# Down projection of a streaming-encoder block: a fourth group of seven products in the first chunk pair, and no plain blocks between its groups

## Chip, core and metric

One core of one Trainium2 chip runs the whole block. The metric is device microseconds of an execution; the time of the kernel before is the median of three runs. The profile is of one execution. PE is the matmul engine (TensorE), DVE is VectorE, ACT is ScalarE, SP issues the weight loads.

## The reference, cut to the part that is changed

The last step of the layer is a gated channel mixer on 256 tokens, D_MODEL = 2048, D_FF = 5632:

```python
h = rmsnorm(x, g_ffn_pre[l])
u = causal_dwconv(h @ w_up[l], ffn_conv_w[l])
gate, val = jnp.split(u, 2, axis=-1)
x = x + rmsnorm((jax.nn.silu(gate) * val) @ w_down[l], g_ffn_post[l])
```

The change concerns the product with `w_down` (5632 x 2048) alone, called the down projection below. All is float32.

## The kernel before

**Accuracy by halves.** Every float32 operand of a matmul is split into a high half (a rounded copy, made by ACT) and a low half (the rest, a subtraction on DVE). A product of two operands is three matmuls: high x high, high x low, low x high.

**Blocks.** `w_down` comes in 88 blocks (c, i): column chunk c of four (512 columns each), 256 rows i of 22. A plain block (`down_multiply`) is 2 row tiles x 2 token tiles x 3 = 12 matmuls into the banks `C_bank(c, t)`; chunks c and c + 2 use the same banks. SP loads each block (512 KB) into one of four `raw` slots once the slot's last reader on DVE is through. ACT writes the high half into `w_hi[n % 4]` when unit n - 4 is through PE, DVE the low half into `w_lo[n % 4]`, and PE waits for `lo_ready` of its unit. A unit is one such step of PE, in one order n = 0, 1, ... that all engines follow; `unit` holds the numbers.

**Groups of seven products** (`seven(p, f)`). The chunks are taken in two pairs, p = 0 (chunks 0 and 1) and p = 1 (2 and 3). For the row blocks 2f and 2f + 1 the four block products of a pair (2 x 2 halves of rows and columns against 2 x 2 halves of tokens and rows) are computed with seven products instead of eight, Strassen's way in Winograd's form. A product is 2 x 3 = 6 matmuls. On the weights' side DVE makes four differences (`difference`, into `B_sum` and `w_sum`); the third waits for a slot (`block_done`) before it writes the one for Q7. On the activations' side `left_sums(f)` makes five sums on DVE (`whole` and `S_sum`), `left_hi(f)` on ACT and `left_lo(f)` on DVE split them into `S_hi`, `S_lo`. They are made once and serve both pairs. Three products gather in the banks Q1, Q5, Q6, Q7 over all groups of a pair, `fold(p)` combines these at the end, and `add(c)` adds the result to the chunk's banks. Between the products of a group stand four plain blocks s1, s4, s7, s9 (the list `INNER`), so that a group is 11 units: Q1, s1, Q5, Q7, s4, Q6, C(1,0), s7, C(0,0), s9, C(0,1).

**Order of the first pair.** `PRE` (12 plain blocks), three groups with two plain blocks (`BETWEEN`) after the first and after the second, `POST` (four plain blocks of chunk 1). While `PRE` runs, the last chunk of the up projection (j = 10) is still being finished by `gate_done` and `value_done`: evacuation, moves by SP (16 small transfers a half), turn on DVE (`up_turn`), three taps, Silu, product and split of the activation. These are attached to steps i of `PRE` on ACT and DVE.

**From pair to pair.** When chunk 0 is complete, DVE adds the fold (`add(0)`), ACT squares the chunk's two banks for the norm (`down_squares(0)`), DVE multiplies them by the gain into `y_down` (`down_out(0)`), and then PE may overwrite the banks: it waits for `down_y` ahead of `PRE[1]`. The same goes for chunk 1 ahead of the second unit of the second pair's first group.

**The engines' queues run in program order.** What is written ahead of a low half on DVE delays it.

Of the kernel before, what the change touches and what calls it, by code (L numbers as in the profile page):

```python
# [20 lines left out]
AHEAD = 1  # L21
# [3 lines left out]
PLAIN = 1  # L25
QUADS = (3, 4)


def build_block_kernel(nc, x, mem, g_mix_pre, w_in, w_gate, b_gate, conv_w, w_conv_out,
# [50 lines left out]
    with ExitStack() as ctx:  # L80
# [232 lines left out]
        def value_block(j, b):  # L313
            return value_conv[:, bass.ds(BPC * j + b, 1), :].rearrange("p a t -> p (a t)")

        PRE = ([(0, i) for i in range(6, 18)], [(2, i) for i in range(8, 12)])
        INNER = (([(1, i) for i in range(6, 10)], [(0, 20), (0, 21), (1, 10), (1, 11)], [(1, i) for i in range(14, 18)]),
                 ([(3, i) for i in range(8, 12)], [(2, i) for i in range(12, 16)], [(3, i) for i in range(12, 16)],
                  [(2, 16), (2, 17), (3, 16), (3, 17)]))
        BETWEEN = (([(0, 18), (0, 19)], [(1, 12), (1, 13)], []), ([], [], [], []))  # L320
        POST = ([(1, i) for i in range(18, 22)], [(2, i) for i in range(18, 22)] + [(3, i) for i in range(18, 22)])
        FIRST = {(0, 6), (1, 6), (2, 8), (3, 8)}
        G_UNITS = 11
# [4 lines left out]
        for p in range(2):  # L328
# [5 lines left out]
            for f in range(QUADS[p]):  # L334
                g = QUADS[0] * p + f
                at_group[p, f] = u
                b11, b12, b21, b22 = (2 * p, 2 * f), (2 * p + 1, 2 * f), (2 * p, 2 * f + 1), (2 * p + 1, 2 * f + 1)
                s1, s4, s7, s9 = INNER[p][f]
                loads += [b11, b12, s1, b22, s4, s7, b21, s9]
                for b, place, du in ((s1, 2, 1), (s4, 7, 4), (b22, 9, 6), (s7, 10, 7), (b21, 12, 8), (s9, 13, 9)):  # L340
                    freed[b] = (dve_at + place, 0, u + du + 1)
                freed[b11], freed[b12] = (dve_at + 1, 1, 4 * g + 1), (dve_at + 3, 1, 4 * g + 2)
                for b, du in ((s1, 1), (s4, 4), (s7, 7), (s9, 9)):
                    unit[b] = u + du
                u, dve_at = u + G_UNITS, dve_at + 15
                for b in BETWEEN[p][f]:
                    unit[b] = u
                    loads.append(b)
                    freed[b] = (dve_at, 0, u + 1)
                    u, dve_at = u + 1, dve_at + 1  # L350
            for b in POST[p]:
# [311 lines left out]
        def _(act):  # L663
# [384 lines left out]
            def seven(p, f):  # L1048
# [5 lines left out]
                down_split(s1)  # L1054
                if p == 0 and f == 0:
                    value_done(NUP - 1, 7)
                elif p == 0:
                    left_hi(f)
# [4 lines left out]
                down_split((2 * p + 1, 2 * f + 1), n + 6)  # L1063
                down_split(s7)
                down_split((2 * p, 2 * f + 1), n + 8)
                down_split(s9)
# [4 lines left out]

            for i, b in enumerate(PRE[0]):
                down_split(b)
                gate_done(NUP - 1, i)
                value_done(NUP - 1, i - 5 if i - 5 < 7 else -1)
                if i == 4:
                    left_hi(0)
            for f in range(QUADS[0]):
                seven(0, f)
                for b in BETWEEN[0][f]:  # L1080
                    down_split(b)
            for b in POST[0]:
                down_split(b)
            for i, b in enumerate(PRE[1]):
                down_split(b)
                if i == 0:
                    down_squares(0)
                if i == 1:
                    left_hi(3)
            for f in range(QUADS[1]):  # L1090
# [17 lines left out]
        def _(dve):  # L1108
# [510 lines left out]
            def seven(p, f):  # L1619
# [14 lines left out]
                down_split(s1)  # L1634
                if p == 0 and f:
                    left_lo(f)
# [9 lines left out]
                if p == 0 and f == 0:  # L1646
                    value_done(NUP - 1, 7)
                down_lo(n + 6, b22)
# [4 lines left out]
                down_lo(n + 8, b21)  # L1653
                down_split(s9)
                down_lo(n + 10, B_sum)

            for i, b in enumerate(PRE[0]):
                down_split(b)
                gate_done(NUP - 1, i)
                value_done(NUP - 1, i - 5 if i - 5 < 7 else -1)  # L1660
                if i == 3:
                    left_sums(0)
                if i == 6:
                    left_lo(0)
            for f in range(QUADS[0]):
                seven(0, f)
                for i, b in enumerate(BETWEEN[0][f]):
                    down_split(b)
                    if i == 0:
                        left_sums(f + 1)  # L1670
            fold(0)
            for b in POST[0]:
                down_split(b)
            add(0, last_group(0) + G_UNITS)
            dve.wait_ge(glast_in, 16)
            for i, b in enumerate(PRE[1]):
                down_split(b)
                if i == 0:
                    left_sums(3)
                if i == 1:  # L1680
                    down_out(0)
                if i == 2:
                    left_lo(3)
                if i == 3:
# [28 lines left out]
        def _(pe):  # L1713
# [296 lines left out]
            for f in range(QUADS[0]):  # L2010
                seven(0, f)
                for b in BETWEEN[0][f]:
                    pe.wait_ge(act_lo_done, AHEAD + b[1] // 2 + 1)
                    down_multiply(b)
            for b in POST[0]:
                down_multiply(b)
            pe.wait_ge(down_y, 1)
            for b in PRE[1]:
                down_multiply(b)
            pe.wait_ge(s_ready, 4)  # L2020
            for f in range(QUADS[1]):
# [33 lines left out]
```

## Time and profile before

| | us |
|---|---|
| median of 3 runs (1633.03 to 1633.43) | 1633.08 |
| profiled execution | 1633.22 |
| its span, first to last instruction | 1631.4 |
| PE busy | 1621.4 |
| DVE busy | 1090.4 |
| ACT busy | 859.0 |

The page sums the engines over the whole span; the down projection is its last part, from about 1393 us. What an engine does in order is read from the timeline: start, duration, engine and line, and in brackets how long the engine was idle before it and who released it. For the rate of matmuls the distance of two starts counts, since their shown durations overlap.

### The profile page before, as it was taken

How to read it: one execution, taken by the hardware profiler on the slowest of the kernel's cores; microseconds unless marked ns; L12 is line 12 of the kernel's file. 1: busy time of each engine (PE TensorE's matmuls, PEld its weight loads, DVE VectorE, ACT ScalarE, POOL GpSimd, SP SyncE). 2: the span in 40 equal slices, each digit the busy share in tenths (PEclk: the TensorE clock that was granted, in tenths of full speed). 3: DMA queues.
4: the chain of work that ended last, by engine and by line, in shares of the span. 5: the costliest groups of instructions: out<-in, count | busy, mean ns of one | idle time of the engine just before them, and what ended most of it. 6: DMA issues, size and time to landing. Idle time of an engine off the chain costs nothing.

```text
span 1631.4 us, 21990 instructions
## 1 busy us (share of the span) xinstructions
PE 1621.4 (99%) x7225; PEld 1337.7 (82%) x7225; DVE 1090.4 (67%) x1463; ACT 859.0 (53%) x1080; POOL 54.4 (3%) x117
## 2 busy tenths in 40 slices
PE   9999999999999999999999999999999999999998
PEld 7888888888888888888888888888888888888886
DVE  5654565655566666666665757777667677799886
ACT  6744444444444444444445656656665665555553
POOL 2500000000000000000000000000000000000000
PEclk9999999999999999999999999999999999999999
DMA  8877666777666766676666477777777777666564
GB/s 283 284 218 217 196 185 188 228 214 217 191 206 196 236 208 211 193 234 211 222 223 225 125 221 216 219 219 220 217 219 215 211 216 224 217 221 204 193 207 155
DMA packets 207788, 346.75 MB, mean 213 GB/s; under 512 B 28953, under 2 KB 52330, under 8 KB 207210
## 3 DMA queue, kind: packets, MB, share of 16 engines
q1 hardware_dynamic: 201033, 342.48, 67.3%
q0 software_dynamic: 2048, 2.10, 0.4%
q10 hardware_dynamic: 4640, 1.33, 0.3%
q8 instruction: 37, 0.61, 0.2%
q14 instruction: 30, 0.24, 0.0%
HBM read 318.02 MB, written 2.10 MB: 196 GB/s over the span
## 4 chain that ended last, share of the span: by engine, by line
PE 96%; DVE 1%; DMA 1%; SPq 0%; ACT 0%; issue 0%; POOL 0%; DVEq 0%; ACTq 0%; POOLq 0%
PE PS L1724 24%; PE PS L1725 24%; PE PS L1726 24%; PE PS L1856 3%; PE PS L1858 3%; PE PS L1857 3%; PE PS L1971 3%; PE PS L1973 3%; PE PS L1972 3%; PE PS L1956 1%; PE PS L1958 1%; PE PS L1957 1%; PE PS L1894 1%; PE PS L1892 1%; PE PS L1893 1%; DMA raw<-in_w_down_dram 1%
## 5 line engine op out<-in xcount | busy, mean ns | idle before, releaser
L1112 DVE TENSOR_TENSOR w_lo<-raw,w_hi 128x1024 fp32r<-128x1024 f32 x479 | 582.8, 1223 | 454.0 <-ACT w_hi L676 452.8
L676 ACT ACTIVATE w_hi<-raw 128x1024 fp32r<-128x1024 f32 x479 | 504.9, 1059 | 497.6 <-PE PS L1726 436.3
L1724 PE MATMUL PS<-w_hi,hT_hi 128*128 128x512 f32 x1504 | 587.7, 391 | 0.0
L1726 PE MATMUL PS<-w_hi,hT_lo 128*128 128x512 f32 x1504 | 585.2, 389 | 0.0
L1725 PE MATMUL PS<-w_lo,hT_hi 128*128 128x512 f32 x1504 | 585.2, 389 | 0.0
L1724 PEld LDWEIGHTS PS<-w_hi,hT_hi 128*128 128x128 f32 x1504 | 282.3, 188 | 61.4 <-issue 2.7
L1726 PEld LDWEIGHTS PS<-w_hi,hT_lo 128*128 128x128 f32 x1504 | 282.3, 188 | 58.8
L1725 PEld LDWEIGHTS PS<-w_lo,hT_hi 128*128 128x128 f32 x1504 | 282.3, 188 | 58.1
L1030 ACT ACTIVATE w_hi<-raw 128x1024 fp32r<-128x1024 f32 x81 | 85.6, 1059 | 67.9 <-PE PS L1973 40.8
L1586 DVE TENSOR_TENSOR w_lo<-raw,w_hi 128x1024 fp32r<-128x1024 f32 x81 | 97.8, 1219 | 23.6 <-ACT w_hi L1030 22.3
L1971 PE MATMUL PS<-w_hi,act_hi 128*128 128x512 f32 x240 | 93.5, 389 | 0.0
L1972 PE MATMUL PS<-w_lo,act_hi 128*128 128x512 f32 x240 | 93.4, 389 | 0.0
L1973 PE MATMUL PS<-w_hi,act_lo 128*128 128x512 f32 x240 | 93.4, 389 | 0.0
L1971 PEld LDWEIGHTS PS<-w_hi,act_hi 128*128 128x128 f32 x240 | 45.0, 188 | 9.6 <-issue 0.4
L1973 PEld LDWEIGHTS PS<-w_hi,act_lo 128*128 128x128 f32 x240 | 45.0, 188 | 9.4
L1972 PEld LDWEIGHTS PS<-w_lo,act_hi 128*128 128x128 f32 x240 | 45.0, 188 | 9.3
L1724 PE MATMUL PS<-w_hi,memT_hi 128*128 128x512 f32 x124 | 48.6, 392 | 0.4 <-DVE memT_lo L1120 0.4
L1726 PE MATMUL PS<-w_hi,memT_lo 128*128 128x512 f32 x124 | 48.3, 390 | 0.0
L1725 PE MATMUL PS<-w_lo,memT_hi 128*128 128x512 f32 x124 | 48.3, 389 | 0.0
L965 ACT ACTIVATE up_stage<-PS,r_h 128x512 f32<-128x512 f32 x44 | 27.9, 685 | 36.7 <-PE PS L1726 36.4
L1726 PE MATMUL PS<-w_hi,mixT_lo 128*128 128x512 f32 x96 | 37.3, 389 | 0.0
L1724 PE MATMUL PS<-w_hi,mixT_hi 128*128 128x512 f32 x96 | 37.3, 389 | 0.0
(243 smaller groups left out, 1634.2 us busy)
## 6 DMA issues: line engine op xcount, KB each, us to landing
raw<-in_w_up_dram SPq DMA_DIRECT2D x176, 512.0 KB, 4.0
raw<-in_w_in_dram SPq DMA_DIRECT2D x112, 512.0 KB, 4.1
raw<-in_w_gate_dram SPq DMA_DIRECT2D x96, 512.0 KB, 4.5
raw<-in_w_down_dram SPq DMA_DIRECT2D x88, 512.0 KB, 4.4
raw<-in_w_mem_kv_dram SPq DMA_DIRECT2D x32, 512.0 KB, 5.8
raw<-in_w_o_dram SPq DMA_DIRECT2D x32, 512.0 KB, 4.3
up_moved<-up_stage SPq DMA_DIRECT2D x352, 32.0 KB, 2.8
raw<-in_w_conv_out_dram SPq DMA_DIRECT2D x16, 512.0 KB, 3.7
```

Of the source, the lines that this page charges most:

```text
L676: nc.scalar.activation(w_hi[i % RING][:], raw[i % RING][:], ACT.Copy).then_inc(hi_ready, inc)
L1030: nc.scalar.activation(w_hi[n % RING][:], src[:], ACT.Copy).then_inc(hi_ready, 1)
L1112: nc.vector.tensor_tensor(w_lo[i % RING][:], raw[i % RING][:], w_hi[i % RING][:].bitcast(F32), ALU.subtract).then_inc(lo_ready, inc)
L1586: nc.vector.tensor_tensor(w_lo[n % RING][:], src[:], w_hi[n % RING][:].bitcast(F32), ALU.subtract).then_inc(lo_ready, 1)
L1724: nc.tensor.matmul(o, a_hi, b_hi, start=first, stop=False)
L1725: nc.tensor.matmul(o, a_hi, b_lo, start=False, stop=False)
L1726: last = nc.tensor.matmul(o, a_lo, b_hi, start=False, stop=last_k)
L1856: nc.tensor.matmul(ACC[1][:, t, :], hi[:, k, s], w_hi[i % RING][:, c, :], start=k == 0, stop=False)
L1857: nc.tensor.matmul(ACC[1][:, t, :], hi[:, k, s], w_lo[i % RING][:, c, :], start=False, stop=False)
L1971: nc.tensor.matmul(C_bank(cc, t), act_hi[:, k, s], b_hi, start=first and c == 0, stop=False, skip_group_check=not first)
L1972: nc.tensor.matmul(C_bank(cc, t), act_hi[:, k, s], b_lo, start=False, stop=False, skip_group_check=not first)
L1973: last = nc.tensor.matmul(C_bank(cc, t), act_lo[:, k, s], b_hi, start=False, stop=c == KB - 1, skip_group_check=not first)
```

## The change

The first pair gets a fourth group too (`QUADS`). Its activation sums, until now made in the second pair, are made in the first: the second group's in `PRE`, the third's and fourth's at the end of the second and third group. `BETWEEN` is gone: the groups follow each other at once. `PRE` of the first pair has 10 blocks instead of 12, `POST` two instead of four. The last chunk's value half is finished one step earlier in `PRE`, its last two steps on DVE inside the first group. `add(0)` moves behind the first low half of the second pair.

```diff
--- before.py
+++ after.py
@@ -23,7 +23,7 @@
 SQ = 32
 WARM = 6
 PLAIN = 1
-QUADS = (3, 4)
+QUADS = (4, 4)
 
 
 def build_block_kernel(nc, x, mem, g_mix_pre, w_in, w_gate, b_gate, conv_w, w_conv_out,
@@ -313,13 +313,13 @@
         def value_block(j, b):
             return value_conv[:, bass.ds(BPC * j + b, 1), :].rearrange("p a t -> p (a t)")
 
-        PRE = ([(0, i) for i in range(6, 18)], [(2, i) for i in range(8, 12)])
-        INNER = (([(1, i) for i in range(6, 10)], [(0, 20), (0, 21), (1, 10), (1, 11)], [(1, i) for i in range(14, 18)]),
+        PRE = ([(0, i) for i in range(8, 18)], [(2, i) for i in range(8, 12)])
+        INNER = (([(1, i) for i in range(8, 12)], [(0, 18), (0, 19), (1, 12), (1, 13)], [(0, 20), (0, 21), (1, 14), (1, 15)],
+                  [(1, i) for i in range(16, 20)]),
                  ([(3, i) for i in range(8, 12)], [(2, i) for i in range(12, 16)], [(3, i) for i in range(12, 16)],
                   [(2, 16), (2, 17), (3, 16), (3, 17)]))
-        BETWEEN = (([(0, 18), (0, 19)], [(1, 12), (1, 13)], []), ([], [], [], []))
-        POST = ([(1, i) for i in range(18, 22)], [(2, i) for i in range(18, 22)] + [(3, i) for i in range(18, 22)])
-        FIRST = {(0, 6), (1, 6), (2, 8), (3, 8)}
+        POST = ([(1, 20), (1, 21)], [(2, i) for i in range(18, 22)] + [(3, i) for i in range(18, 22)])
+        FIRST = {(0, 8), (1, 8), (2, 8), (3, 8)}
         G_UNITS = 11
 
         unit, at_group = {}, {}
@@ -343,11 +343,6 @@
                 for b, du in ((s1, 1), (s4, 4), (s7, 7), (s9, 9)):
                     unit[b] = u + du
                 u, dve_at = u + G_UNITS, dve_at + 15
-                for b in BETWEEN[p][f]:
-                    unit[b] = u
-                    loads.append(b)
-                    freed[b] = (dve_at, 0, u + 1)
-                    u, dve_at = u + 1, dve_at + 1
             for b in POST[p]:
                 unit[b] = u
                 loads.append(b)
@@ -1052,9 +1047,7 @@
                 if p == 1 and f == 0:
                     down_squares(1)
                 down_split(s1)
-                if p == 0 and f == 0:
-                    value_done(NUP - 1, 7)
-                elif p == 0:
+                if p == 0 and f > 1:
                     left_hi(f)
                 summed_hi(n + 2, k + 1, B_sum)
                 summed_hi(n + 3, k + 2, w_sum[(n + 3) % RING])
@@ -1062,6 +1055,8 @@
                 summed_hi(n + 5, k + 3, B_sum)
                 down_split((2 * p + 1, 2 * f + 1), n + 6)
                 down_split(s7)
+                if p == 0 and f == 0:
+                    value_done(NUP - 1, 7)
                 down_split((2 * p, 2 * f + 1), n + 8)
                 down_split(s9)
                 if f == QUADS[p] - 1:
@@ -1072,21 +1067,19 @@
             for i, b in enumerate(PRE[0]):
                 down_split(b)
                 gate_done(NUP - 1, i)
-                value_done(NUP - 1, i - 5 if i - 5 < 7 else -1)
+                value_done(NUP - 1, i - 4)
                 if i == 4:
                     left_hi(0)
+                if i == 8:
+                    left_hi(1)
             for f in range(QUADS[0]):
                 seven(0, f)
-                for b in BETWEEN[0][f]:
-                    down_split(b)
             for b in POST[0]:
                 down_split(b)
             for i, b in enumerate(PRE[1]):
                 down_split(b)
                 if i == 0:
                     down_squares(0)
-                if i == 1:
-                    left_hi(3)
             for f in range(QUADS[1]):
                 seven(1, f)
             for b in POST[1]:
@@ -1632,7 +1625,9 @@
                 if p == 1 and f == 0:
                     down_out(1)
                 down_split(s1)
-                if p == 0 and f:
+                if p == 0 and f == 0:
+                    left_lo(1)
+                elif p == 0 and f > 1:
                     left_lo(f)
                 landed((2 * p + 1, 2 * f + 1))
                 dve.wait_ge(block_done, n + 3 - RING + 1)
@@ -1644,7 +1639,7 @@
                 down_split(s4)
                 down_lo(n + 5, B_sum)
                 if p == 0 and f == 0:
-                    value_done(NUP - 1, 7)
+                    value_done(NUP - 1, 6)
                 down_lo(n + 6, b22)
                 down_split(s7)
                 landed((2 * p, 2 * f + 1))
@@ -1652,35 +1647,34 @@
                 difference(B_sum, b21, B_sum)
                 down_lo(n + 8, b21)
                 down_split(s9)
+                if p == 0 and f == 0:
+                    value_done(NUP - 1, 7)
                 down_lo(n + 10, B_sum)
+                if p == 0 and f in (1, 2):
+                    left_sums(f + 1)
 
             for i, b in enumerate(PRE[0]):
                 down_split(b)
                 gate_done(NUP - 1, i)
-                value_done(NUP - 1, i - 5 if i - 5 < 7 else -1)
+                value_done(NUP - 1, i - 4)
                 if i == 3:
                     left_sums(0)
                 if i == 6:
                     left_lo(0)
+                if i == 7:
+                    left_sums(1)
             for f in range(QUADS[0]):
                 seven(0, f)
-                for i, b in enumerate(BETWEEN[0][f]):
-                    down_split(b)
-                    if i == 0:
-                        left_sums(f + 1)
             fold(0)
             for b in POST[0]:
                 down_split(b)
-            add(0, last_group(0) + G_UNITS)
             dve.wait_ge(glast_in, 16)
             for i, b in enumerate(PRE[1]):
                 down_split(b)
                 if i == 0:
-                    left_sums(3)
+                    add(0, last_group(0) + G_UNITS)
                 if i == 1:
                     down_out(0)
-                if i == 2:
-                    left_lo(3)
                 if i == 3:
                     add(1, N_DN + unit[POST[0][-1]] + 1)
             for f in range(QUADS[1]):
@@ -2009,15 +2003,11 @@
                 down_multiply(b)
             for f in range(QUADS[0]):
                 seven(0, f)
-                for b in BETWEEN[0][f]:
-                    pe.wait_ge(act_lo_done, AHEAD + b[1] // 2 + 1)
-                    down_multiply(b)
             for b in POST[0]:
                 down_multiply(b)
             pe.wait_ge(down_y, 1)
             for b in PRE[1]:
                 down_multiply(b)
-            pe.wait_ge(s_ready, 4)
             for f in range(QUADS[1]):
                 seven(1, f)
             for b in POST[1][:RING]:
```

## Rows read from the trace of the kernel before

**Rows 1.** The page, parts 1 and 4: busy time by engine; chain by engine.
```profile
PE 1621.4 (99%) x7225; PEld 1337.7 (82%) x7225; DVE 1090.4 (67%) x1463; ACT 859.0 (53%) x1080; POOL 54.4 (3%) x117
...
PE 96%; DVE 1%; DMA 1%; SPq 0%; ACT 0%; issue 0%; POOL 0%; DVEq 0%; ACTq 0%; POOLq 0%
```

**Rows 2.** Timeline, PE, down projection: start us, us, engine, line, operation, output<-inputs.
```profile
1409.65 0.47 PE L1971 MATMUL PS<-w_hi,act_hi 128*128 128x512 f32 x1
...
1431.74 0.50 PE L1956 MATMUL PS<-w_hi,S_hi 128*128 128x512 f32 x1
...
1509.43 0.39 PE L1971 MATMUL PS<-w_hi,act_hi 128*128 128x512 f32 x1
...
1540.71 0.39 PE L1956 MATMUL PS<-w_hi,act_hi 128*128 128x512 f32 x1
...
1546.15 0.39 PE L1956 MATMUL PS<-w_hi,S_hi 128*128 128x512 f32 x1
```

**Rows 3.** Timeline, DVE, start of the down projection; brackets: idle before, releaser.
```profile
1408.27 1.23 DVE L1586 TENSOR_TENSOR w_lo<-raw,w_hi 128x1024 fp32r<-128x1024 f32 x1 [3.03 <-ACT w_hi L1030]
...
1410.55 1.22 DVE L1586 TENSOR_TENSOR w_lo<-raw,w_hi 128x1024 fp32r<-128x1024 f32 x1
1411.69 1.42 DVE L1439 STREAM_TRANSPOSE turned_sb<-up_moved 128x256 f32<-128x256 f32 x4
1413.03 1.18 DVE L1586 TENSOR_TENSOR w_lo<-raw,w_hi 128x1024 fp32r<-128x1024 f32 x1
...
1416.97 1.66 DVE L1446 SCALAR_TENSOR_TENSOR value_conv<-turned_sb,up_taps,value_conv 128x255 f32<-128x255 f32 x4
1418.55 1.22 DVE L1586 TENSOR_TENSOR w_lo<-raw,w_hi 128x1024 fp32r<-128x1024 f32 x1
```

**Rows 4.** Timeline, DVE, second pair, around the start of its second group.
```profile
1533.91 1.22 DVE L1586 TENSOR_TENSOR w_lo<-B_sum,w_hi 128x1024 fp32r<-128x1024 f32 x1
1536.63 1.23 DVE L1586 TENSOR_TENSOR w_lo<-raw,w_hi 128x1024 fp32r<-128x1024 f32 x1 [1.49 <-ACT w_hi L1030]
...
1540.98 1.22 DVE L1592 TENSOR_TENSOR w_sum<-raw,raw 128x1024 f32<-128x1024 f32 x1 [0.86 <-PE PS L1958]
...
1544.52 1.22 DVE L1586 TENSOR_TENSOR w_lo<-w_sum,w_hi 128x1024 fp32r<-128x1024 f32 x1
```

**Rows 5.** Tile up_moved, window 1406.1 to 1406.8: issues, time to landing in us.
```profile
L550 SPq DMA_DIRECT2D up_moved<-up_stage x2: 590/590/591, 1405.6 to 1406.2; - x2
...
DMA to landing us min/median/max: 3.8/3.9/4.0
```

**Rows 6.** Timeline, DVE, the five sums of the second group and what follows.
```profile
1443.93 1.22 DVE L1569 TENSOR_TENSOR whole<-act_hi,act_lo 128x1024 f32<-128x1024 f32 x1
...
1446.66 2.35 DVE L1586 TENSOR_TENSOR w_lo<-raw,w_hi 128x1024 fp32r<-128x1024 f32 x2
```

**Rows 7.** Timeline, ACT, the first group: a high half that waited for its load.
```profile
1424.05 1.06 ACT L1030 ACTIVATE w_hi<-raw 128x1024 fp32r<-128x1024 f32 x1 [4.24 <-DMA raw<-in_w_down_dram]
```

**Rows 8.** Timeline, DVE and ACT, from the first pair to the second.
```profile
1501.05 1.29 DVE L1616 TENSOR_TENSOR PS<-PS,y_down 128x512 f32<-128x512 f32 x2
...
1502.50 0.58 ACT L1024 ACTIVATE y_down<-PS 128x512 f32<-128x512 f32 x1
...
1507.70 1.28 DVE L1561 TENSOR_TENSOR y_down<-PS,g_last 128x512 f32<-128x512 f32 x2
...
1513.62 0.60 ACT L1024 ACTIVATE y_down<-PS 128x512 f32<-128x512 f32 x1
...
1515.13 1.06 ACT L1030 ACTIVATE w_hi<-raw 128x1024 fp32r<-128x1024 f32 x1
```

**Rows 9.** Windows: stretch, us, busy (x) of PE, PEld, DVE, ACT, POOL; granted clock, DMA.
```profile
1410.00:1432.00 22.00, 21.93 (x97) 17.86 (x96) 20.34 (x27) 13.07 (x17) 0.00 (x0) 1.00 0.72 241
...
1624.00:1626.00 2.00, 0.00 (x0) 0.00 (x0) 0.99 (x3) 0.56 (x2) 0.73 (x2) 0.97 0.48 179
1626.00:1628.00 2.00, 0.00 (x0) 0.00 (x0) 2.00 (x4) 0.00 (x0) 0.00 (x0) 0.50 0.32 119
```

## Prediction

> **What bounds the kernel now.** I read the page first: TensorE (PE) is busy 99% of the span and carries 96% of the chain that ended last, VectorE (DVE) only 67% [rows 1]. So a saving is a saving in matmuls, as long as nobody else makes PE wait. Next the timeline of PE in the down projection, where the reader looks at starts, not durations: from 1509.43 to 1540.71 it issues four plain blocks and a group, 4 x 12 + 90 = 138 matmuls in 31.28 us, one each 0.2267 us. A plain block (12 matmuls) is 2.72 us, a product (6) 1.36 us, a group (7 products, 4 plain blocks) 20.40 us. In the whole projection PE pauses twice, a few tenths each, ahead of 1409.65 and of 1431.74, where the first matmul shows 0.47 and 0.50 us instead of 0.39 [rows 2]. Third, the timeline of DVE in the same stretch. This is the view that decides the case: back to back, DVE starts an operation each 1.14 us (1410.55 to 1411.69), a tap each 1.58 us (1416.97 to 1418.55), a turn each 1.34 us [rows 3]. A group holds 11 low halves and 4 differences, 15 x 1.14 = 17.1 us of DVE in 20.40 us of PE. In the back-to-back groups of the second pair DVE has two idle stretches: before the first low half of a group (next slot 1533.91 + 1.14 = 1535.05, start 1536.63: 1.58 us) and before the difference for Q7 (0.9 us): about 2.5 us a group [rows 4]. Plain blocks between groups give 2.72 - 1.14 = 1.58 us more each. The change takes those blocks out of the first pair and puts DVE work in.
>
> **What it removes.** Eight plain blocks, 96 matmuls, become one group of 90: 6 x 0.2267 = 1.36 us less PE time [rows 2]. Loads stay 88. The raw slots follow the order of the second pair, where PE never waits for a load.
>
> **First stretch, through the first group.** Before unit 6, nothing differs. Then DVE gets, in ten blocks instead of twelve: the turn of the value half one step earlier (ahead of S_lo(0)), the five sums of the second group, its S_lo in group 0; product and low half of the last activation chunk both go into group 0. I lay the DVE queue out in its order, from rows:
> - lo(6) starts 1408.27 as now; its next slot is 1409.41 [rows 3]. The turn needs the last of 16 moves, issued at 1406.23, landed after 3.8 us: 1410.1 [rows 5]. Now it stands behind two other operations and waits for nothing; moved up it holds DVE for 0.7 us, and lo(7) is queued behind it.
> - turn 1410.10, S_lo 1411.44, lo(7) 1412.58; five sums take 1443.93 to 1446.66 = 2.73 us [rows 6]: lo(8) 1416.45, tap 1417.59, lo(9) 1419.17, tap 1420.31.
> - Group 0: first low half 1421.89, difference 1423.03, plain block 1424.17, S_lo(1) 1425.31, difference for Q7 1426.45, and from there to Q7's own low half 3.54 us (1540.98 to 1544.52) [rows 4]: 1429.99, ready 1.22 us later, 1431.2.
>
> Loads don't decide there: a load behind a freed slot reached ScalarE (ACT) 4.28 us after the low half that freed it (1418.55 + 1.22 to 1424.05) [rows 3, 7]. The plain block's load follows lo(8) (end 1417.67): its high half can start at 1421.95, before DVE's turn for it at 1424.17.
> Now Q7 starts at 1431.74 [rows 2], and two blocks fewer ahead of it would bring that to 1426.30. With DVE's queue PE gets there at about 1431.25: **4.95 us late**, in pauses of 0.7 to 1.5 us before units 7, 8, 11, 12 and 13. Bounds: without the landing 4.2; with 1.0 more for ACT in between, 6.0. I take 4.95, since each step is a row of the same operation. After Q7 DVE has eleven operations, 12.5 us, until the next group's first low half, PE 15 us: the second group starts with DVE on time.
>
> **Groups 2 and 3.** The sums of group 2 and 3 stand at the end of group 1 and 2 (2.73 us [rows 6]), S_lo just ahead of the difference for Q7 (1.14 us): 3.87 us for 2.51 us of idle time [rows 4]. That difference starts 1.36 us late. Q7's low half ends at 1545.74, 0.41 us before PE takes it at 1546.15 [rows 2, 4]; so PE pauses 1.36 - 0.41 = 0.95, with 0.15 for the restart (the first matmul after the pause at 1431.74 lasts 0.50 instead of 0.39 [rows 2]) 1.1 us, twice: **2.2 us**. Bounds 0 (if the start of the queue runs further ahead than I think) and 3.1 (if the lateness of group 2 is handed on to 3).
>
> **Between the pairs.** PE starts the second pair only after down_out(0). Now four plain blocks (10.88 us) cover that chain: add at 1501.05, PE at 1509.43 with no pause, although five sums stood inside [rows 2, 8]. After it only two cover it, 5.44 us, and the add is queued one low half later. From T, the end of the last group's last product: the high half of the pair's first block waits for the unit four back, s9, which ends at T - 1.36, so its low half runs T - 0.1 to T + 1.1; the add starts T + 1.04 and takes 1.29; squares 0.16 later; the two squares hold ACT for 1.51 (1513.62 to 1515.13) and the high half of the second block is queued behind them: T + 4.0 to T + 5.1; on DVE its low half (1.14) stands ahead of down_out(0) (1.28): T + 7.55 [rows 8]. PE has been idle since T + 5.44: **2.2 us** with the restart; between 1.5 (if the add goes ahead of that low half) and 3. From there everything shifts alike; the second pair is untouched, and add(1), which can start once the two blocks are done at T + 5.6, is needed a product after the second pair's first four blocks, at T + 7.6 + 10.9 + 1.4 = T + 19.9.
>
> **Sum.** -1.36 + 4.95 + 2.2 + 2.2 = +8.0 us. The profiled execution took 1633.22 us (span 1631.4, so 1.8 around it): 1641.2. The median of the runs shown is 0.14 lower: 1641.1.
>
> **A rule to weigh.** In the rows DVE's start-to-start time of 1.14 us is shorter than an operation's 1.22 us [rows 3]. The Trainium skill, "VectorE: DVE Perf Modes", section "The DRAIN you can't avoid", says that the next operation does not start until the pipe is empty. Read to the letter that would space the low halves at 1.22 us, and the 14 operations of the first stretch would cost 1.1 us more (an estimate from that page and the row). The row decides; I keep 1.14.
>
> **Rivals.**
> - *DVE's queue covers itself* (the other side: no slower). Place: the differences for Q7. If the new operations fall into the 2.5 us of idle time per group, and PE's lead at the border hides the chain, only the saving is left: 1633.1 - 1.4 = 1631.7. For it: the second pair's groups run back to back without a pause. It decides if the extra DVE work of a group stays under 2.5 + 0.4 us; it is 3.87 in two groups. Chance 0.09.
> - *Only some of it shows*: either the first stretch or the border and groups 2 and 3 are covered. 1633.1 - 1.4 + 4.4 = 1636.1 with the latter alone, 1633.1 - 1.4 + 4.95 = 1636.7 with the former, up to 1639 with parts of both. Chance 0.18, a third of that below 1636.4.
> - *The clock falls in the new pauses.* At the end of the kernel PE has no work from 1623.8, and the granted clock is 0.97 in 1624 to 1626 and 0.50 (1.2 GHz) from 1626 [rows 9]: an idle stretch about as long as the border's. Then some matmuls run at half pace: if it is a block, 2.7 us more, 1644. Against it: it is 1.00 through 1410 to 1432, pauses included. The Trainium skill, "TensorE: Matmul & The Clock Gate", section "HAM oscillation — how this bites in real kernels", has the clock fall after long waits of PE; no row here shows it between matmuls. Chance 0.10.
> - *It doesn't do what it says*: 6 matmuls not gone or more gone. The order lists hold each of the 88 blocks once, so no more than 0.01.
> - *Faster than by 0.2%* needs 3.3 us; the saving gives 1.36, and both pauses now seen are a few tenths. Chance 0.02.
>
> **How the numbers follow.** Forecast (DVE bounds the first stretch, two Q7 pauses, border pause) 0.60, 1641.1, its own range by the bounds 1637.4 (4.2 + 0 + 1.5 - 1.4 = 4.3) to 1643.8 (6.0 + 3.1 + 3 - 1.4 = 10.7). The range goes from 1636.4 to 1644.5: it leaves out the covered case, the lower third of the partial one and the two small ones, 0.18 together. About 0.2% (3.3 us) is what a measurement of this kernel can tell from no change: faster 0.02, same 0.16 (0.09 + 0.06 + 0.01), slower 0.82.
>
> **What would show it.** In the profile of the changed kernel: 7219 matmuls instead of 7225; pauses of PE at lines of down_multiply and product ahead of 1432, put down to the low halves of DVE; DVE without idle from the turn to Q7; a wait for DVE ahead of Q7 in groups 2 and 3 and none in group 1; one pause of about 2 us ahead of the second pair, put down to down_out(0). Wrong would be: DVE idle before a pause of PE (then it is ACT or a load), or no pause at the border.

## The result, and the profile after

| | before | after |
|---|---|---|
| median, five runs each | 1633.43 us | 1640.84 us |
| lowest to highest | 1633.03 to 1633.51 | 1640.49 to 1643.41 |
| profiled execution | 1633.22 | 1643.41 |
| its span | 1631.4 | 1641.6 |
| matmuls | 7225 | 7219 |

The changed kernel is slower: ratio 1.0049, 95% interval 1.0038 to 1.0059. The forecast was 1641.1 us. The profiled execution is the slowest of its five, 2.6 us above the median; its trace, beside that of e9_control (the same kernel again, profiled in an execution of 1640.70 us), says why (below, the sum and the clock).

The page of the kernel after, parts 1 and 4, beside [rows 1]:

```profile
PE 1625.1 (99%) x7219; PEld 1338.1 (82%) x7219; DVE 1098.6 (67%) x1470; ACT 862.1 (53%) x1083; POOL 54.8 (3%) x117
...
PE 94%; DVE 3%; SPq 1%; DMA 1%; ACT 0%; issue 0%; POOL 0%; DVEq 0%; ACTq 0%; POOLq 0%
```

PE is still busy 99% and the chain still lies on it to 94%, but 3% of it is DVE now, where it was 1%. The 6 matmuls are gone, and PE's busy time has grown by 3.7 us. More than that the sums over the span don't show; where PE waits has to be read in the stretch itself. The view of waits of PE in the kernel after (line, releaser: us in total, times, longest) names who holds it:

```profile
PE PS L1965 <- DVE w_lo L1579: 2.9, 4, 1.3
PE PS L1950 <- DVE w_lo L1579: 2.5, 4, 0.7
PE PS L1965 <- DVE y_down L1554: 1.8, 1, 1.8
```

L1965 is a plain block, L1950 a product, L1579 the low half on DVE, L1554 down_out. In the kernel before this view lists no wait of PE in this part. The timeline of PE (start, duration, and in brackets the idle time before with what ended it) in the down projection, beside [rows 2], gives the places:

```profile
1393.62 0.39 PE L1965 MATMUL PS<-w_hi,act_hi 128*128 128x512 f32 x1
...
1410.30 0.47 PE L1965 MATMUL PS<-w_hi,act_hi 128*128 128x512 f32 x1 [0.19 <-DVE w_lo L1579]
...
1414.60 0.47 PE L1965 MATMUL PS<-w_hi,act_hi 128*128 128x512 f32 x1 [1.30 <-DVE w_lo L1579]
...
1418.47 0.47 PE L1965 MATMUL PS<-w_hi,act_hi 128*128 128x512 f32 x1 [0.86 <-DVE w_lo L1579]
...
1426.16 0.47 PE L1965 MATMUL PS<-w_hi,act_hi 128*128 128x512 f32 x1 [0.60 <-DVE w_lo L1579]
...
1429.57 0.47 PE L1950 MATMUL PS<-w_hi,S_hi 128*128 128x512 f32 x1 [0.42 <-DVE w_lo L1579]
...
1431.87 0.50 PE L1950 MATMUL PS<-w_hi,S_hi 128*128 128x512 f32 x1 [0.68 <-DVE w_lo L1579]
...
1473.81 0.50 PE L1950 MATMUL PS<-w_hi,S_hi 128*128 128x512 f32 x1 [0.67 <-DVE w_lo L1579]
...
1495.35 0.50 PE L1950 MATMUL PS<-w_hi,S_hi 128*128 128x512 f32 x1 [0.69 <-DVE w_lo L1579]
...
1517.87 0.50 PE L1965 MATMUL PS<-w_hi,act_hi 128*128 128x512 f32 x1 [1.80 <-DVE y_down L1554]
```

The stretch starts 0.43 us later than in the profiled execution of before (first matmul at 1393.62, there 1393.19), ahead of everything that was changed. Then PE waits at units 6, 7, 8, 11 (the first group's first plain block), 12 (Q5) and 13 (Q7), nowhere in the second group, at Q7 in the third and fourth (1473.81, 1495.35), and for down_out(0) at 1517.87.

To sum up a stretch, take the distance of each two starts less 0.2267 us: 5.7 us through the first group's Q7 (before: 0.6), 2.2 at the two later Q7, 3.7 between the pairs. Hence 5.1 + 2.2 + 3.7 + 0.43 - 1.36 = 10.1 us; the two profiled executions are 10.19 us apart.

DVE in the first stretch, and ACT ahead of it, beside [rows 3] and [rows 6]:

```profile
1407.83 1.06 ACT L1025 ACTIVATE w_hi<-raw 128x1024 fp32r<-128x1024 f32 x1 [5.23 <-DMA raw<-in_w_down_dram]
...
1408.93 1.23 DVE L1579 TENSOR_TENSOR w_lo<-raw,w_hi 128x1024 fp32r<-128x1024 f32 x1 [3.48 <-ACT w_hi L1025]
1410.79 1.43 DVE L1432 STREAM_TRANSPOSE turned_sb<-up_moved 128x256 f32<-128x256 f32 x4 [0.64 <-DMA up_moved<-up_stage]
...
1414.38 1.22 DVE L1562 TENSOR_TENSOR whole<-act_hi,act_lo 128x1024 f32<-128x1024 f32 x1
...
1417.10 1.22 DVE L1579 TENSOR_TENSOR w_lo<-raw,w_hi 128x1024 fp32r<-128x1024 f32 x1
...
1424.80 1.22 DVE L1579 TENSOR_TENSOR w_lo<-raw,w_hi 128x1024 fp32r<-128x1024 f32 x1
1425.94 1.22 DVE L1574 TENSOR_TENSOR S_lo<-S_sum,S_hi 128x1024 fp32r<-128x1024 f32 x1
1427.07 1.22 DVE L1585 TENSOR_TENSOR w_sum<-raw,raw 128x1024 f32<-128x1024 f32 x1
...
1430.60 1.22 DVE L1579 TENSOR_TENSOR w_lo<-w_sum,w_hi 128x1024 fp32r<-128x1024 f32 x1
```

The turn waits 0.64 us for its last move. From there to Q7's low half (1430.60) no operation shows an idle time: turn, S_lo(0), lo(7), sums (1414.38 to 1417.10), lo(8) and so on, one behind the other. Each pause of PE ends just behind one of these low halves: lo(8) is through at 1418.32, PE starts at 1418.47. Ahead of the turn it is otherwise: the low half of unit 6 (1408.93) comes after 3.48 us in which DVE is idle, waiting for ACT's high half, and ACT had waited 5.23 us for that block's load.

Between the pairs, DVE and ACT in order of the work, beside [rows 8]:

```profile
1510.53 1.23 DVE L1579 TENSOR_TENSOR w_lo<-raw,w_hi 128x1024 fp32r<-128x1024 f32 x1 [0.78 <-ACT w_hi L1025]
1511.67 1.29 DVE L1609 TENSOR_TENSOR PS<-PS,y_down 128x512 f32<-128x512 f32 x2
...
1512.99 0.60 ACT L1019 ACTIVATE y_down<-PS 128x512 f32<-128x512 f32 x1 [2.57 <-DVE PS L1609]
...
1514.30 2.94 ACT L1025 ACTIVATE w_hi<-raw 128x1024 fp32r<-128x1024 f32 x3
...
1515.39 1.23 DVE L1579 TENSOR_TENSOR w_lo<-raw,w_hi 128x1024 fp32r<-128x1024 f32 x1 [2.42 <-ACT w_hi L1025]
1516.53 1.28 DVE L1554 TENSOR_TENSOR y_down<-PS,g_last 128x512 f32<-128x512 f32 x2
```

The last group ends at about 1510.46 (T). The low half of the second pair's first block is put ahead of the add, which starts at T + 1.2; the squares (1512.99) hold ACT until the three high halves from 1514.30; the low half at 1515.39 is put ahead of down_out(0) at 1516.53. PE was through with its two blocks at T + 5.44 = 1515.90 and starts at 1517.87.

### The profile page after: what moved, and what is told of

Same layout as the page of the kernel before. It is cut to its first block, busy times and chain, and to the rows that moved or that the text cites. A ratio compares the mean times of both kernels' runs of the same rounds, so it can differ in the third digit from the quotient of the medians.

```text
span 1641.6 us, 21989 instructions
## 1 busy us (share of the span) xinstructions
PE 1625.1 (99%) x7219; PEld 1338.1 (82%) x7219; DVE 1098.6 (67%) x1470; ACT 862.1 (53%) x1083; POOL 54.8 (3%) x117
## 4 chain that ended last, share of the span: by engine, by line
PE 94%; DVE 3%; SPq 1%; DMA 1%; ACT 0%; issue 0%; POOL 0%; DVEq 0%; ACTq 0%; POOLq 0%
PE PS L1718 24%; PE PS L1720 24%; PE PS L1719 24%; PE PS L1850 3%; PE PS L1852 3%; PE PS L1851 3%; PE PS L1965 2%; PE PS L1966 2%; PE PS L1967 2%; PE PS L1950 1%; PE PS L1951 1%; PE PS L1952 1%; DVE w_lo L1579 1%; PE PS L1886 1%; PE PS L1888 1%; PE PS L1887 1%
## 5 line engine op out<-in xcount | busy, mean ns | idle before, releaser
L1579 DVE TENSOR_TENSOR w_lo<-raw,w_hi 128x1024 fp32r<-128x1024 f32 x80 | 96.6, 1220 | 24.8 <-ACT w_hi L1025 23.7
L1965 PE MATMUL PS<-w_hi,act_hi 128*128 128x512 f32 x224 | 88.4, 394 | 4.7 <-DVE w_lo L1579 2.9
L1966 PE MATMUL PS<-w_lo,act_hi 128*128 128x512 f32 x224 | 87.9, 392 | 0.0
L1967 PE MATMUL PS<-w_hi,act_lo 128*128 128x512 f32 x224 | 87.7, 392 | 0.0
L1965 PEld LDWEIGHTS PS<-w_hi,act_hi 128*128 128x128 f32 x224 | 42.3, 189 | 15.6 <-issue 4.5
L1719 PE MATMUL PS<-w_lo,mixT_hi 128*128 128x512 f32 x96 | 37.3, 389 | 0.0
```

What stands on the lines that cost most here:

```text
L1579: nc.vector.tensor_tensor(w_lo[n % RING][:], src[:], w_hi[n % RING][:].bitcast(F32), ALU.subtract).then_inc(lo_ready, 1)
L1719: nc.tensor.matmul(o, a_hi, b_lo, start=False, stop=False)
L1965: nc.tensor.matmul(C_bank(cc, t), act_hi[:, k, s], b_hi, start=first and c == 0, stop=False, skip_group_check=not first)
L1966: nc.tensor.matmul(C_bank(cc, t), act_hi[:, k, s], b_lo, start=False, stop=False, skip_group_check=not first)
L1967: last = nc.tensor.matmul(C_bank(cc, t), act_lo[:, k, s], b_hi, start=False, stop=c == KB - 1, skip_group_check=not first)
```

## The experiments

The runs come in three groups, each with runs of the kernel before on the same chip, whose medians were 1633.57 (e1 to e4), 1633.44 (e5 to e7) and 1633.72 us (e8 to e10). "The changed kernel" had 1640.84, and 1641.26 as e9_control.

**e1_border: the chain between the pairs, put first.** One reordering on DVE:

```diff
             for i, b in enumerate(PRE[1]):
-                down_split(b)
                 if i == 0:
                     add(0, last_group(0) + G_UNITS)
                 if i == 1:
                     down_out(0)
+                down_split(b)
```

> The changed kernel with one reordering on DVE between the pairs: add(0) ahead of the low half of the pair's first block, down_out(0) ahead of that of the second. Theory (DVE and ACT queues put 2.1 us of the chain add, squares, down_out behind the end of the first pair): the chain ends about T + 4.6, before PE is through with the two last blocks at T + 5.44, so PE doesn't pause there: 1640.8 - 2.1 = 1638.7 us. Clock theory: the slow matmuls at 1.2 GHz that the profiled execution shows after that pause go with it, so executions agree within 0.5 us instead of 2.9. Rival (the two blocks are too few whatever the order): the pause keeps at least 1.5 us, 1640.2.

Measured: 1639.27 us, six runs from 1638.71 to 1639.97, 5.7 above the kernel before beside it instead of 7.4. The waits of PE are those of the first stretch and of the groups alone:

```profile
PE PS L1965 <- DVE w_lo L1579: 3.1, 4, 1.4
PE PS L1950 <- DVE w_lo L1579: 2.5, 4, 0.7
```

The wait for down_out is gone, and PE shows no pause between the pairs. The two blocks are enough cover if the chain goes first: the cause was the order of DVE's queue. The spread is 1.3 us, not 0.5 as expected, but the kernel before spread by 1.6 beside it as well. The median is 0.6 above the expected 1638.7; in the profiled execution (1639.42) the first stretch has 5.9 us of pauses, the most of all that have this order.

**e2_turn and e10_turn: the wait for the last move.** S_lo(0) is put ahead of the turn, in step 6:

```diff
                 down_split(b)
+                if i == 6:
+                    left_lo(0)
                 gate_done(NUP - 1, i)
                 value_done(NUP - 1, i - 4)
 ...
-                if i == 6:
-                    left_lo(0)
```

> The changed kernel with S_lo(0) ahead of the turn of the value half in step 6 of the first pair's plain blocks. Theory (the turn waits for its last move, with everything queued behind it): the 0.64 us of idle time of DVE ahead of the turn is filled, and since DVE is back to back from there to Q7, the whole is given back: 1640.2. Rival (DVE has room further on, ACT or a load sets the pauses): no difference, 1640.8.

Measured: 1640.75 us, four runs from 1640.11 to 1641.91: no difference to be told. In the trace PE's pause ahead of unit 7 had shrunk from 1.46 to 0.77 us and the stretch's sum from 5.7 to 5.2, so it was run again beside the changed kernel itself:

> e2_turn again, beside the changed kernel on the same chip, since its times left open whether the order of turn and S_lo(0) brings anything: the pauses of its profiled execution were 0.6 us shorter, its median 0.1 us below. Theory (DVE is back to back from the turn on): 0.6 us less than e9_control in the lowest executions and in the median. Rival (a load or ACT takes it back): within 0.2 us.

> The changed kernel itself, beside e10_turn on the same chip: 1640.7 to 1640.9, and some executions 1.5 to 2.5 us more, those whose clock falls behind the pause between the pairs.

Measured: e9_control 1641.26 (1640.70 to 1642.18), e10_turn 1641.40 (1640.03 to 1641.99). The medians don't tell the two apart. The lowest do, 0.67 apart, but the traces don't put that down to the order: e9_control's lowest execution is the profiled one, and its first stretch has as few pauses (5.0 us) as that of e10_turn's profiled execution (5.0). In e9_control unit 6 had not waited at all, and the turn waited less:

```profile
1409.74 1.42 DVE L1432 STREAM_TRANSPOSE turned_sb<-up_moved 128x256 f32<-128x256 f32 x4 [0.39 <-DMA up_moved<-up_stage]
```

The projection itself starts 0.37 us earlier in e10_turn's. What the traces do show for the order is a shorter pause at unit 7: 0.74 to 0.77 us with S_lo(0) first (four traces), 1.14 to 1.60 with the turn first (seven). The other kernels with this stretch unchanged have sums of 5.6 to 5.9 (e1_border, e7_long, e8_pool_late; the changed kernel 5.7), so 0.6 us is likely, and not shown as time. e10_turn's profiled execution (1641.99) also has slow matmuls behind the pause between the pairs (the granted clock, behind the five engines, is 0.51):

```profile
1517.30:1520.80 3.50, 3.50 (x10) 2.72 (x9) 2.54 (x4) 0.00 (x0) 0.00 (x0) 0.51 0.73 252
```

**e3_move: the second group's sums in another place.** They go to the end of the first group, its S_lo into the second, as for the groups behind:

```diff
-                if p == 0 and f == 0:
-                    left_lo(1)
-                elif p == 0 and f > 1:
+                if p == 0 and f:
                     left_lo(f)
 ...
-                if p == 0 and f in (1, 2):
+                if p == 0 and f < 3:
                     left_sums(f + 1)
 ...
-                if i == 7:
-                    left_sums(1)
```

> The changed kernel with the second group's five sums at the end of the first group, and its S_lo in the second group, as the third and fourth have theirs. Theory (DVE is the bound from the turn to the second group, so its work has only changed its place): pauses of 3.5 us ahead of Q7 of the first group go, one of 2.6 us comes ahead of Q7 of the second: 1639.9. Rival (it is where the sums stand, and behind the first group there is room): the 3.5 us are gained and not given back, 1637.3.

Measured: 1640.88 us (1640.57 to 1641.98). PE's timeline:

```profile
1413.87 0.47 PE L1959 MATMUL PS<-w_hi,act_hi 128*128 128x512 f32 x1 [1.24 <-DVE w_lo L1577]
...
1445.42 0.47 PE L1959 MATMUL PS<-w_hi,act_hi 128*128 128x512 f32 x1 [0.71 <-DVE w_lo L1577]
...
1448.83 0.47 PE L1944 MATMUL PS<-w_hi,S_hi 128*128 128x512 f32 x1 [0.42 <-DVE w_lo L1577]
...
1451.13 0.51 PE L1944 MATMUL PS<-w_hi,S_hi 128*128 128x512 f32 x1 [0.68 <-DVE w_lo L1577]
```

Most of the pauses of units 8, 11, 12 and 13 have gone (the first stretch's sum is 2.1 us), and three have come in the second group, which had none: its first plain block, Q5 and Q7, 2.9 us with what stands around them. The work changed its place and so did the pauses: 5.0 us in both groups together, where the changed kernel has 5.8 in its profiled execution and 5.0 in e9_control's. So the 0.9 us that the theory left as a gain are not told from the spread; the rival's 3.5 us were far off.

**e4_nosums: 11.6 us of DVE left out.** No sums and splits for the second to fourth group; their products take the first group's. With them three splits of 1.06 us on ACT are left out:

```diff
-                if i == 7:
-                    left_sums(1)
 ...
-                if p == 0 and f in (1, 2):
-                    left_sums(f + 1)
 ...
-                product(n + 2, Q5, S_hi[f][:, 0, :, :], S_lo[f][:, 0, :, :], f == 0)
+                product(n + 2, Q5, S_hi[0][:, 0, :, :], S_lo[0][:, 0, :, :], f == 0)
```

> The changed kernel without the sums and splits of the second to fourth group (all groups use the first group's, so this part of the computation is left out): 3 x (2.73 + 1.14) = 11.6 us less on DVE, the matmuls stay. Theory (DVE's queue): the pauses of units 8, 11, 12, 13 (3.5 us) and the two ahead of Q7 in groups 2 and 3 (2.1 us) go, those of the turn and between the pairs stay: 1640.8 - 5.6 = 1635.2. Rival (loads or ACT take over where DVE gives way): less than half of it, above 1638.

Measured: 1635.44 us (ten runs, 1635.17 to 1637.24), as the theory had it to 0.2. PE's waits:

```profile
PE PS L1953 <- DVE y_down L1550: 1.8, 1, 1.8
...
PE PS L1953 <- DVE w_lo L1575: 1.5, 2, 1.3
```

What stays is down_out (1.8 us) and the low halves of units 6 and 7; the first stretch's sum is 2.4 us, 3.3 less than in the changed kernel, and the 2.2 us at the two later Q7 are gone. No pause of PE behind a load or ACT comes up where DVE gave way. That ACT's three splits mattered is not ruled out by this run alone; against it stands that DVE in the changed kernel had no idle time from the turn to Q7. Unit 6 goes on waiting for its load, by way of ACT and DVE.

**e5_all: all three at once.** e4_nosums with the orders of e1_border and e2_turn, so that the places add up or don't.

> e4_nosums (sums and splits of the second to fourth group left out) with the reorderings of e1_border and e2_turn as well. Theory (the three places of pauses are all there is, and they add up): 1635.4 less 2.1 between the pairs and 0.7 at the turn is 1632.6, 0.9 below the kernel before beside it (1.36 for the six matmuls, less some 0.5 for pauses still there ahead of units 6 and 7); executions within 0.5 us or as narrow as those of before, without the 1.6 us that three of e4_nosums' ten executions had on top. Rival (something else in the group order costs, such as loads): not below the kernel before.

Measured: 1634.16 us (ten runs, 1633.62 to 1634.72), 1.5 more than expected and 0.7 above the kernel before (95% interval of the ratio 0.9994 to 1.0014, so the two are not told apart), not 0.9 below. The pause between the pairs and those at the Q7 of groups 2 and 3 are gone; the first stretch still has 2.8 us. ACT and DVE there:

```profile
1412.33 1.71 ACT L970 ACTIVATE value_conv<-turned_sb,up_taps 128x256 f32<-128x256 f32 x4 [1.74 <-DVE turned_sb L1428]
1413.94 2.94 ACT L1025 ACTIVATE w_hi<-raw 128x1024 fp32r<-128x1024 f32 x3
...
1415.02 1.23 DVE L1575 TENSOR_TENSOR w_lo<-raw,w_hi 128x1024 fp32r<-128x1024 f32 x1 [1.62 <-ACT w_hi L1025]
```

The turn moved behind S_lo(0), the value half's first tap on ACT follows it (1412.33), and the high half of unit 8 stands behind that tap: DVE, now with room, waits 1.62 us for it, and what it does after that is late again. So my expectation, that 0.7 us come off at the turn whatever DVE has to do, was wrong: with the sums gone, the value half's own chain (move, turn, tap, taps) holds DVE back, and pauses stand ahead of units 7, 11 and 13 (0.8, 0.8 and 0.4 us).

**e6_pool and e8_pool_late: the sums on GpSimd.** It is idle in this part. In e6_pool it makes the sums of three groups as early as it can; in e8_pool_late those of the third and fourth alone, behind Q7 of the group before. Both have the order of e1_border, and e6_pool that of e2_turn.

```diff
+            for f in range(2, 4):
+                pool.wait_ge(block_done, N_DN + at_group[0, f - 1] + 4)
 ...
+                nc.gpsimd.tensor_tensor(whole[f][:], act_hi[:, k, :].bitcast(F32), act_lo[:, k, :].bitcast(F32), ALU.add).then_inc(s_sums, 1)
```

> The changed kernel with the reorderings of e1_border and e2_turn, the five sums of the second to fourth group on GpSimd, which is idle there, and S_lo of the second group in the second group. Nothing is left out. Theory (only DVE's time counts): like e5_all, 1632.7, since one S_lo of 1.14 us a group fits into the 2.5 us that DVE idles in one. Rival (GpSimd and DVE get in each other's way in SBUF): DVE's operations with two inputs are longer than 1.22 us while GpSimd works, pauses of PE come back at those places, 1634 or more.

Measured: 1641.32 us, 7.9 above the kernel before beside it, where e1_border was 5.7 above. Timeline of e6_pool, GpSimd (POOL) and DVE:

```profile
1400.49 3.16 POOL L658 TENSOR_TENSOR whole<-act_hi,act_lo 128x1024 f32<-128x1024 f32 x1 [467.21 <-DVE S_sum L1583]
...
1401.31 5.25 DVE L1453 SCALAR_TENSOR_TENSOR gate_conv<-turned_sb,up_taps,gate_conv 128x255 f32<-128x255 f32 x4
...
1421.07 2.52 POOL L658 TENSOR_TENSOR whole<-act_hi,act_lo 128x1024 f32<-128x1024 f32 x1
...
1421.31 3.37 DVE L1593 TENSOR_TENSOR w_lo<-raw,w_hi 128x1024 fp32r<-128x1024 f32 x1
```

The first sum takes GpSimd 3.16 us (DVE: 1.22), and the four taps that DVE runs meanwhile take 5.25 us instead of 1.66; a low half 3.37 instead of 1.22. In this stretch DVE has no time to lose: PE's longest pause stands behind that low half (1421.31 to 1424.68). In the third and fourth group, where the sums were taken away, PE pauses no more, as the theory had it. Contention is not the whole of it: in the profiled execution (1642.35) the granted clock fell inside that pause, and the matmuls behind it were slow, 1.3 us in all. PE's pause, and a window at its end:

```profile
1424.82 0.76 PE L1973 MATMUL PS<-w_hi,act_hi 128*128 128x512 f32 x1 [3.79 <-DVE w_lo L1593]
...
1424.24:1424.80 0.56, 0.00 (x0) 0.01 (x1) 0.56 (x2) 0.00 (x0) 0.56 (x1) 0.50 0.00 0
```

> e1_border (add(0) and down_out(0) ahead of the low halves) with the five sums of the third and fourth group on GpSimd, begun behind Q7 of the group before, where the low halves have 2 us and more of lead; those of the second group stay on DVE. In e6_pool the same sums took GpSimd 6.5 to 7 us a group, and the DVE operations beside them 3 to 5 us more than their usual time, against 2.73 us for the sums on DVE itself. Contention theory: DVE loses as much as it saves, so Q7 of the groups 2 and 3 still waits about 0.8 us each, and the time is e1_border's, 1639.3, or more. Place theory (only the place in e6_pool was bad): those pauses go, 2.2 us less, 1637.1.

Measured: 1640.88 us (1640.54 to 1641.12), 7.2 above the kernel before beside it, again more than e1_border's 5.7. Timeline of e8_pool_late:

```profile
1453.56 3.40 POOL L659 TENSOR_TENSOR whole<-act_hi,act_lo 128x1024 f32<-128x1024 f32 x1 [521.11 <-PE PS L1967]
...
1453.49 4.55 DVE L1596 TENSOR_TENSOR w_lo<-raw,w_hi 128x1024 fp32r<-128x1024 f32 x2
1457.97 1.76 DVE L1602 TENSOR_TENSOR B_sum<-raw,B_sum 128x1024 f32<-128x1024 f32 x1
1459.65 3.44 DVE L1596 TENSOR_TENSOR w_lo<-raw,w_hi 128x1024 fp32r<-128x1024 f32 x2
1463.01 1.75 DVE L1596 TENSOR_TENSOR w_lo<-B_sum,w_hi 128x1024 fp32r<-128x1024 f32 x1
...
1474.02 0.50 PE L1965 MATMUL PS<-w_hi,S_hi 128*128 128x512 f32 x1 [0.68 <-DVE w_lo L1596]
```

Two low halves, 2.35 us back to back, take 4.55 us beside GpSimd. The six operations shown take 4.4 us more than usual (2.20 + 0.54 + 1.09 + 0.53), where 2.73 us of sums had been taken off DVE; beside the fourth group's sums it is 4.4 again. The Q7 pauses of groups 2 and 3 are as they were (0.85 and 0.79 us), and smaller ones came in between: 4.4 us instead of 2.2. The place theory falls, and the contention theory had the loss too small.

**e7_long: a longer pause between the pairs.** down_out(0) behind the low half of the fourth block, so that PE is idle 4.2 instead of 2.0 us:

```diff
-                if i == 1:
+                if i == 3:
                     down_out(0)
```

> The changed kernel with down_out(0) behind the low half of the pair's fourth block instead of the second: 2 x 1.14 = 2.3 us more of the pause between the pairs. Queue theory alone: 1640.8 + 2.3 = 1643.1 in the executions whose clock stays, as in e4_nosums, where three of ten took 1.6 us more at a lower mean clock. Clock theory (the longer PE idles, the more often the clock falls to 1.2 GHz behind it): with a pause of 4.3 instead of 2.0 us all executions have the slow matmuls, 1.6 us or more on top: 1644.7 or more. Rival (the slow executions have nothing to do with the pause): as often as in the changed kernel, about one in three.

Measured: 1645.75 us (four runs, 1644.57, 1645.46, 1646.05, 1646.63), all at a mean clock of 0.998 or 0.997. The profiled execution's windows (busy time of PE, PEld, DVE, ACT, POOL, granted clock, DMA) show it:

```profile
1515.80:1519.90 4.10, 0.07 (x1) 0.00 (x0) 4.10 (x6) 1.25 (x2) 0.00 (x0) 1.00 0.45 153
...
1520.80:1524.20 3.40, 3.40 (x10) 2.62 (x9) 0.28 (x1) 0.00 (x0) 0.00 (x0) 0.53 0.55 202
```

The profiled execution (1645.46) is 4.8 us above e9_control's (1640.70), whose clock stayed at 1.00. 2.3 of them are the longer pause. The 12 distances of starts from its end to the return of the pace take 4.45 us and not 12 x 0.2267 = 2.72, which is 1.7 more; 0.1 of it is a slower start that e9_control has too, so 1.6 are the clock's. The other 0.9 lie in the first stretch, 5.8 us against 5.0, ahead of what this run changes. The other three executions were not profiled. That all four lie over the 1643.1 of the queue theory, by 1.5 to 3.5 us, and have the lower mean clock fits the clock theory; a trace shows it for one.

## Why the prediction came out as it did

**DVE bounds the first stretch** (predicted 4.95 us; Q7 at 1431.25): Q7 started at 1431.87, in a stretch that was 0.43 late from its first matmul on, so 0.2 behind the forecast. The turn waited for its move as predicted, 0.64 us for 0.7. The pauses stand ahead of the units named, and unit 6's own grew a little. e4_nosums shows that the sums and S_lo make 3.3 us of them; e3_move shows that a later place does not help. The forecast took the start of the queue, the low half of unit 6, from one row as fixed. It follows a load, by way of ACT, and moved: it starts 15.08 us after the projection's first matmul before the change, 15.30 in the changed kernel's trace and 14.76 in e9_control's.

**Groups 2 and 3** (2.2 us; two pauses of 0.95 plus restart): two pauses of 0.84 and 0.85, with the slower starts around them 2.2 together. The second group had none, as forecast.

**Between the pairs** (2.2 us): 1.97 us. The chain was laid out with down_out starting at T + 6.27; it started at T + 6.07. e1_border shows that it is the order on DVE: with add(0) and down_out(0) ahead of the two low halves that the forecast had counted in front of them, the pause is gone.

**The saving** (1.36 us): 6 matmuls are gone, and PE's pace is as before. No run shows it as a gain, since every variant has over 1.36 us of pauses more than the kernel before; the least is e5_all with 2.1 more.

**The sum**: without the clock's 1.6 us and the late start, the measured terms give 5.1 + 2.2 + 2.1 - 1.36 = 8.0 us, as the forecast had it (4.95 + 2.2 + 2.2 - 1.36 = 8.0), while the medians are 7.4 apart. e9_control's profiled execution, near the median, is 7.5 us above that of before: 4.4 + 2.2 + 2.1 - 1.36 and 0.16 of a later start. So the 0.6 between is in the first stretch, 4.4 us where the forecast had 4.95: unit 6 got its load earlier and the turn its move. In the five profiled executions with that order the term is 4.4 to 5.3. The mechanism held in each; that the total came within 0.3 us of the median is in part luck, as the start of this stretch alone moves it by more.

**The rivals.** "DVE's queue covers itself" is out. "The clock falls in the new pauses" was given 0.10 and was half right. In the changed kernel's windows, beside [rows 9]:

```profile
1515.00:1518.00 3.00, 1.20 (x6) 0.70 (x5) 2.61 (x4) 2.24 (x3) 0.00 (x0) 1.00 0.03 12
...
1519.50:1523.00 3.50, 3.50 (x10) 2.69 (x9) 1.78 (x3) 0.82 (x1) 0.00 (x0) 0.53 0.58 184
```

PE is idle from 1515.90 to 1517.87, works on at full pace, and from 1519.5 to 1523 the granted clock is 0.53, close to its lower level of 1.2 GHz; eight matmuls are 0.43 us apart instead of 0.2267 (the first 0.39): 8 x 0.2 = 1.6 us, not the 2.7 that I had set. The same pause, 1.96 us, stands in six profiled executions: the clock fell behind it in two (the changed kernel's and e10_turn's) and stayed at 1.00 in four (e9_control, e2_turn, e3_move, e4_nosums). One more of the changed kernel's five, 1642.17 us at a mean clock of 0.998, may have it as well; the mean clock alone doesn't tell, as executions of the kernel before have 0.998 too, some of the shortest (1632.89 us) among them. So it is part of the spread and not of the median, and for a single execution the chance of 0.10 was set too low. The Trainium skill, "TensorE: Matmul & The Clock Gate", section "HAM oscillation — how this bites in real kernels", has the clock fall after waits of PE; the trace agrees for a pause of 1.97 us in some executions and for the one of 4.2 us in e7_long's profiled execution.

**DVE's spacing**: in the changed kernel too the operations start 1.14 us apart (1424.80 to 1425.94) at 1.22 us each. The row held. The prediction set the Trainium skill, "VectorE: DVE Perf Modes", section "The DRAIN you can't avoid", against it and left out half of what it says: the same paragraph adds that a next operation that is not held starts earlier. The trace agrees with that.

What stays open: whether some order of four groups gets below the kernel before. From the turn to Q7 DVE has no idle time, but ahead of unit 6's low half it is idle for 3.48 us (2.78 in e9_control), and the second group's five sums take 2.73. Their inputs were there: in e6_pool GpSimd began the same sums at 1400.49. No run puts them in that place on DVE. By itself it would hardly be enough: without any sums of the second to fourth group, e5_all's median was still 0.7 above the kernel before.

## What to carry to other kernels

Before you trade matmuls for vector work, lay out the queue of the engine that feeds PE for that stretch, start to start: an engine at 67% over the span can have no free slot where the work goes in, and then nearly each added microsecond comes out as a pause, there or at the next place where the queue is full. Look for the idle time ahead of that stretch too. Count what covered a chain that you leave in place: four plain blocks hid add, squares and gain, two did not, until the chain was put ahead of work that had time. An idle engine is no free engine if its work makes the busy one's operations longer.

## What the runs showed of the hardware

GpSimd's additions of 128 x 1024 float32 took 2.5 to 3.4 us (DVE: 1.22) and stretched what DVE ran beside them: four taps from 1.66 to 5.25 us, two low halves from 2.35 to 4.55. The Trainium skill, "GPSIMD Engine Reference", section "1. Specifications", says that it shares its SBUF interfaces with VectorE and contends with instructions of two SBUF inputs; the runs agree and give the size. Moving 2.73 us of sums a group from DVE to GpSimd made DVE's other operations 4.4 us longer, more than it freed (e8_pool_late).

Where PE paused, the clock's fall came at different moments: behind the pause of 2 us after 1.5 us of matmuls at full pace in the changed kernel and after 0.9 in e10_turn, behind that of 4.2 us after 0.6 in e7_long, and in e6_pool inside the pause, 0.6 us before PE went on. In four other executions a pause of 2 us had no fall behind it.
